# Layer norm behind a convolution: the sum of squares as one column per token block, and the first operand sum moved to half-way

### Which function is being tuned?

```python
def layer_norm(x, g, b):
    mu = jnp.mean(xf, axis=-1, keepdims=True)
    var = jnp.mean(jnp.square(xf - mu), axis=-1, keepdims=True)
    y = (xf - mu) * lax.rsqrt(var + EPS)
    return (y * g + b)

def conformer_conv(h, w_in, dw, dw_b, ln_g, ln_b, w_out):
    a, g = jnp.split(h @ w_in, 2, axis=-1)
    u = a * jax.nn.sigmoid(g)
    u = depthwise_conv(u, dw, dw_b)          # 31 taps along the tokens
    u = layer_norm(u, ln_g, ln_b)            # over 1024 channels
    return jax.nn.silu(u) @ w_out            # 1024 x 1024
```

### Which lines change?

The squares are no longer added on GpSimd nor summed with a matrix of ones. For each block and each of the five token blocks a matmul with the squares as the stationary side and one column of ones as the moving side adds into one column of a 128 x 5 PSUM tile (a small product with the identity opens that group). Root and reciprocal act on 128 x 5. VectorE multiplies the identity by these columns (`rdiag`, 128 x 640), and five matmuls of ones with these diagonals spread the values over all partitions. The load of the root's activation table is put ahead of the squares. Three `modulation` steps come before the column sums, two behind them, three behind the spreading. The columns of the last adaLN group are turned after product 1 and not before it. VectorE multiplies four blocks, does the first row sum, multiplies the other four, then the small adaLN operations, then the other three row sums.

```diff
@@ -456,6 +456,8 @@
 
             return (1, 4, 3, 6, 5, 7)[(out_step(mt, product) - 1) % 6]
 
+        LN_SCALED = 2 * KD + 1
+
         def row_done(l, k):
 
             return 28 * l + out_step(k % 4, 3 if k < 4 else 4)
@@ -501,6 +503,7 @@
         wdiag = scratch[:, 0:2 * NT * P].rearrange("p (c t n) -> p c t n", c=2, t=NT)
         xout = slot_span(0, NT * D).rearrange("p (t n) -> p t n", t=NT)
         gate_row = slot(14).rearrange("p (c n) -> p c n", c=2)
+        rdiag = scratch[:, 2 * HEADS * QK:2 * HEADS * QK + T].rearrange("p (t n) -> p t n", t=NT)
         sq_sum = scratch[:, 0:T]
         sq_one = [scratch[:, T:2 * T], scratch[:, 2 * T:3 * T]]
 
@@ -632,7 +635,7 @@
                             sp.wait_ge(ev("o_t"), NT)
                             sp.wait_ge(ev("pv_mm"), len(GROUP_END))
                         else:
-                            sp.wait_ge(ev("ln_d"), 4 * KD)
+                            sp.wait_ge(ev("ln_d"), LN_SCALED + KD)
                         sp.wait_ge(ev("coef"), DELTA[l])
                         for c, src in enumerate((modT[:, l, 24:24 + KD, 0], delta[:, l, :])):
                             sp.dma_start(shift_rows[2 * l + c].rearrange("(k p) -> p k", p=P), src,
@@ -787,6 +790,8 @@
                                          5: row_sum[:, 0, i, :], 6: row_sum[:, 1, i, :], 7: row_sum[:, 2, i, :]}[product]
                                 last = pe.matmul(PS[:, out_bank(mt, product), 0:SEG], left, right, start=(i == 0), stop=(i == 3))
                             last.then_inc(ev("wo_mm"), 1)
+                        if l == 1 and q == 0 and product == 1:
+                            mod_columns(5)
 
             pe.wait_ge(ev("params_in"), 16 * NPARAM)
             last = pe.transpose(PS[:, 5, 0:P], vrow[:, 0, :], ident)
@@ -1335,17 +1340,24 @@
             for j in range(KD):
                 ln_sums(cv, j, 2, "conv_v", conv_ops(j + 1))
             pe.wait_ge(ev("conv_v"), conv_ops(KD))
-            for n in range(6):
+            for n in range(3):
                 modulation(5 * KD + n)
-            for m in range(KD // 2):
-                pe.wait_ge(ev("conv_p"), adds(KD) + m + 1)
-                for b, c0, c1 in ((0, 0, SAMPLE), (5, CTX0, SPAN)):
-                    last = pe.matmul(PS[:, b, 0:c1 - c0], ones, cv2[:, 2 * m, c0:c1],
-                                     start=(m == 0), stop=(m == KD // 2 - 1))
-                last.then_inc(ev("ln_mm"), 1)
-                if m % 2 == 1:
-                    modulation(5 * KD + 6 + m // 2)
-            mod_columns(5)
+            pe.matmul(PS[:, 4, 0:NT], ident, scT[:, 0, 2:2 + NT], start=True, stop=False)
+            for k in range(KD):
+                pe.wait_ge(ev("ln_sq"), k + 1)
+                for t in range(NT):
+                    c0 = t * P if t < ST else CTX0
+                    last = pe.matmul(PS[:, 4, t:t + 1], cv2[:, k, c0:c0 + P], ones[:, 0:1],
+                                     start=False, stop=(k == KD - 1 and t == NT - 1))
+            last.then_inc(ev("ln_mm"), 1)
+            for n in range(3, 5):
+                modulation(5 * KD + n)
+            pe.wait_ge(ev("ln_d"), LN_SCALED)
+            for t in range(ST):
+                pe.matmul(quad(0)[:, t, :], ones, rdiag[:, t, :], start=True, stop=True)
+            pe.matmul(quad(2)[:, 0, :], ones, rdiag[:, ST, :], start=True, stop=True).then_inc(ev("ln_mm"), 1)
+            for n in range(5, 8):
+                modulation(5 * KD + n)
             project_out(1, lambda i: cvn[:, i, :], lambda i: cvn[:, 4 + i, :])
             moe(1)
 
@@ -1748,17 +1760,18 @@
                     if n == pool_taps(j) // 2 and j + 1 < KD:
                         sigmoid(j + 1)
                         diagonal_taps(j + 1)
+            act.activation(tick[:, 3:4], eps, ACT.Sqrt)
             for k in range(KD):
                 act.wait_ge(ev("ln_d"), 2 * (k + 1))
                 act.activation(cv2[:, k, :], cv[:, k, :], ACT.Square).then_inc(ev("ln_sq"), 1)
 
-            act.wait_ge(ev("ln_mm"), KD + KD // 2)
-            act.activation(PS[:, 0, :], PS[:, 0, :], ACT.Sqrt, bias=eps, scale=1.0 / CONV)
-            act.activation(PS[:, 5, 0:CONTEXT], PS[:, 5, 0:CONTEXT], ACT.Sqrt, bias=eps, scale=1.0 / CONV) \
-                .then_inc(ev("ln_sq"), 1)
-            mod_rows(5)
+            act.wait_ge(ev("ln_mm"), KD + 1)
+            act.activation(ss[:, 1, 0:NT], PS[:, 4, 0:NT], ACT.Sqrt, bias=eps, scale=1.0 / CONV).then_inc(ev("ln_sq"), 1)
+            act.activation(tick[:, 3:4], eps, ACT.Silu)
             for k in range(KD):
-                act.wait_ge(ev("ln_d"), 2 * KD + 2 * (k + 1))
+                if k == 4:
+                    mod_rows(5)
+                act.wait_ge(ev("ln_d"), LN_SCALED + k + 1)
                 act.activation(cvn[:, k, :], cvn[:, k, :], ACT.Silu,
                                bias=vecT[:, 1, V_LNB + k:V_LNB + k + 1],
                                scale=vecT[:, 1, V_LNG + k:V_LNG + k + 1]).then_inc(ev("ln_sq"), 1)
@@ -2078,14 +2091,18 @@
                     dve.wait_ge(ev("sq_add"), (KD - 1) * l + n - 1)
                 tt(sq_sum, sq_sum, sq_one[n % 2], ALU.add).then_inc(ev("sq_add"), 1)
 
-            def row_sums(l, x1, x2):
-
-                first, second = slice(0, SEG), slice(SEG, T)
+            first, second = slice(0, SEG), slice(SEG, T)
+
+            def first_sum(l, x1):
+
                 if l == 0:
                     dve.wait_ge(ev("ot_v"), NT)
                 else:
                     dve.wait_ge(ev("ln_sq"), KD + 1 + 4)
                 tt(row_sum[:, 0], x1[:, :, second], x1[:, :, first], ALU.subtract).then_inc(ev("x_sum"), 1)
+
+            def other_sums(l, x1, x2):
+
                 if l == 0:
                     dve.wait_ge(ev("o_c"), 6)
                     dve.wait_ge(ev("pool_done"), 4)
@@ -2126,7 +2143,8 @@
                 add_square(l, KD - 1)
 
             halves = oT.rearrange("p (i a) t -> p a i t", a=2)
-            row_sums(0, halves[:, 1], halves[:, 0])
+            first_sum(0, halves[:, 1])
+            other_sums(0, halves[:, 1], halves[:, 0])
             add_out(0)
 
             def moe(l):
@@ -2403,17 +2421,26 @@
                                              in1=cv[:, k, c0:c1], op0=ALU.mult, op1=ALU.add).then_inc(ev("ln_d"), 1)
             dve.wait_ge(ev("ln_sq"), KD + 1)
             dve.wait_ge(ev("ln_d"), 2 * KD)
-            dve.reciprocal(PS[:, 0, :], PS[:, 0, :])
-            link(dve.reciprocal(PS[:, 5, 0:CONTEXT], PS[:, 5, 0:CONTEXT]))
-            for k in range(KD):
-                tt(cvn[:, k, 0:SAMPLE], cv[:, k, 0:SAMPLE], PS[:, 0, :], ALU.mult).then_inc(ev("ln_d"), 1)
-                tt(cvn[:, k, SAMPLE:T], cv[:, k, CTX0:SPAN], PS[:, 5, 0:CONTEXT], ALU.mult).then_inc(ev("ln_d"), 1)
-                if k == 2:
-                    mod_bias(5)
-                    dve.wait_ge(ev("mod_c"), MODC + 6)
-                    coef(3)
-                    shift_delta(1)
-            row_sums(1, cvn[:, 0:4, :], cvn[:, 4:8, :])
+            link(dve.reciprocal(ss[:, 1, 8:8 + NT], ss[:, 1, 0:NT]))
+            tt(rdiag, bc(ident.unsqueeze(1), [P, NT, P]), bc(ss[:, 1, 8:8 + NT].unsqueeze(2), [P, NT, P]), ALU.mult) \
+                .then_inc(ev("ln_d"), 1)
+            dve.wait_ge(ev("ln_mm"), KD + 2)
+
+            def scaled(k):
+
+                tt(cvn[:, k, 0:SAMPLE], cv[:, k, 0:SAMPLE], PS[:, 0, :], ALU.mult)
+                tt(cvn[:, k, SAMPLE:T], cv[:, k, CTX0:SPAN], PS[:, 2, 0:CONTEXT], ALU.mult).then_inc(ev("ln_d"), 1)
+
+            for k in range(4):
+                scaled(k)
+            first_sum(1, cvn[:, 0:4, :])
+            for k in range(4, KD):
+                scaled(k)
+            mod_bias(5)
+            dve.wait_ge(ev("mod_c"), MODC + 6)
+            coef(3)
+            shift_delta(1)
+            other_sums(1, cvn[:, 0:4, :], cvn[:, 4:8, :])
             add_out(1)
             moe(1)
 
@@ -2631,10 +2658,6 @@
                     if i >= 1:
                         pool.wait_ge(ev("conv_p"), 1 + i)
                     pool.tensor_tensor(acc, acc, prod[:, i % PRODS, :], ALU.add).then_inc(ev("conv_p"), 1)
-            for m in range(KD // 2):
-                pool.wait_ge(ev("ln_sq"), 2 * m + 2)
-                pool.tensor_tensor(cv2[:, 2 * m, :], cv2[:, 2 * m, :], cv2[:, 2 * m + 1, :], ALU.add) \
-                    .then_inc(ev("conv_p"), 1)
             pool.wait_ge(ev("mod_mm"), 48)
             for q in range(2):
                 weight_sums(1, q)
```

### What did one profiled run look like?

How to read it: one execution, slowest core, us unless ns; L and a number is a source line. 1 busy time by engine, 2 the same in 40 slices (tenths; PEclk the granted TensorE clock), 3 DMA queues, 4 the chain that set the end, 5 groups by cost and what they waited for, 6 DMA issues and landing times.

```text
span 1298.2 us, 20841 instructions
## 1 busy us (share of the span) xinstructions
PE 1179.0 (91%) x6709; PEld 745.4 (57%) x6710; DVE 605.4 (47%) x1381; ACT 381.2 (29%) x786; POOL 420.7 (32%) x617
## 2 busy tenths in 40 slices
PE   6999998989999679999876899999799599999994
PEld 4666797656567445555443666666377355555542
DVE  3120253678676612222111649999785522222226
ACT  2120037656512401111111336665523111111111
POOL 0300010350000024444332449988600144444430
PEclk9999999979999879999998899999899799999997
DMA  9776551010042899999997951110863899999977
GB/s 376 251 290 247 198 195 34 3 66 1 1 98 114 310 372 417 423 423 422 424 423 287 317 185 65 65 66 33 263 206 119 334 380 411 363 419 423 422 282 280
DMA packets 106986, 324.84 MB, mean 250 GB/s; under 512 B 22709, under 2 KB 56475, under 8 KB 84387
## 3 DMA queue, kind: packets, MB, share of 16 engines
q1 hardware_dynamic: 88720, 290.52, 58.0%
q0 software_dynamic: 12144, 21.91, 4.8%
q10 hardware_dynamic: 6051, 11.45, 2.4%
HBM read 314.01 MB, written 26.58 MB: 262 GB/s over the span
## 4 chain that ended last, share of the span: by engine, by line
PE 66%; DMA 13%; SPq 7%; DVE 7%; issue 3%; ACT 3%; POOL 1%; ACTq 0%; POOLq 0%; DVEq 0%
PE PS L1153 13%; PE PS L1297 10%; PE PS L832 9%; PE PS L788 9%; PE PS L1175 6%; SPq L609 3%; DMA ring<-in_ada_w 3%; PE PS L1022 3%; PE PS L1138 3%; PE PS L721 2%; SPq L612 2%; DMA ring<-in_moe_w_down 2%; DMA ring<-in_moe_w_up 2%; DMA arena<-in_moe_w_up 2%; DVE arena L1784 2%
## 5 line engine op out<-in xcount | busy, mean ns | idle before, releaser
L1784 DVE TENSOR_TENSOR arena<-arena,PS 128x128 f32<-128x128 f32 (+3 forms) x109 | 40.2, 385 | 273.9 <-ACT arena L1675 272.7
L1297 PE MATMUL PS<-arena,ring 128*128 128x320 f32 x512 | 141.9, 438 | 4.9 <-issue 4.0
L832 PE MATMUL PS<-ring,arena 128*128 128x256 f32 (+1 forms) x640 | 143.0, 377 | 1.7 <-ACT arena L1487 1.7
L2633 POOL TENSOR_TENSOR arena<-arena 128x655 f32<-128x655 f32 x91 | 129.8, 1426 | 42.8 <-ACT arena L1747 29.7
L1153 PE MATMUL PS<-arena 128*64 128x256 f32 x1152 | 133.2, 382 | 8.5 <-DMA arena<-in_moe_w_up 7.5
L1153 PE MATMUL PS<-ring,arena 128*64 128x256 f32 x1056 | 126.3, 391 | 9.5 <-DMA ring<-in_moe_w_up 7.8
L832 PEld LDWEIGHTS PS<-ring,arena 128*128 128x128 f32 x640 | 116.7, 193 | 28.7 <-issue 14.5
L788 PE MATMUL PS<-arena,ring 128*128 128x320 f32 x448 | 123.8, 439 | 5.1 <-ACT arena L1762 4.8
L1297 PEld LDWEIGHTS PS<-arena,ring 128*128 128x128 f32 x512 | 97.9, 192 | 49.1 <-issue 10.5
L2385 DVE SCALAR_TENSOR_TENSOR PS<-arena,vecT,PS 128x655 f32<-128x655 f32 x124 | 112.1, 904 | 4.2
L788 PEld LDWEIGHTS PS<-arena,ring 128*128 128x128 f32 x448 | 86.2, 193 | 42.7 <-issue 7.6
(11 more groups left out here) (356 smaller groups left out, 1563.1 us busy)
## 6 DMA issues: line engine op xcount, KB each, us to landing
arena<-in_moe_w_up SPq DMA_DIRECT2D x68, 1024.0 KB, 14.6
ring<-in_moe_w_up SPq DMA_DIRECT2D x60, 1024.0 KB, 14.5
ring<-in_ada_w SPq DMA_DIRECT2D x42, 1024.0 KB, 9.6
arena<-in_moe_w_down SPq DMA_DIRECT2D x34, 1024.0 KB, 17.3
ring<-in_moe_w_down SPq DMA_DIRECT2D x30, 1024.0 KB, 16.0
arena<-y_rows ACTq DMA_DIRECT2D x10, 1024.0 KB, 8.8
ring<-in_od_w_in SPq DMA_DIRECT2D x16, 512.0 KB, 6.3
ring<-in_ev_w_in SPq DMA_DIRECT2D x7, 1024.0 KB, 15.9
```

Source lines behind the costliest of these rows:

```text
L832: last = pe.matmul(z_bank(i)[:, 0:n], hT[:, k, t * P:t * P + P], w[:, k, 0:n], start=(k == 0), stop=(k == KD - 1))
L1297: last = pe.matmul(PS[:, 2 * a + n, 0:SEG], w[:, k, a, :], hT[:, k, n * SEG:(n + 1) * SEG], start=(k == 0), stop=(k == KD - 1))
L1784: return dve.tensor_tensor(out, a, b, op)
L2633: pool.tensor_tensor(acc, acc, prod[:, i % PRODS, :], ALU.add).then_inc(ev("conv_p"), 1)
```

### How long did it take before?

| what | value |
|---|---|
| time, median of 3 (range) | 1301.87 us (1301.01 to 1303.36) |
| the profiled execution: its time, its span | 1299.99 us, 1298.2 us |
| busy over the span: TensorE, VectorE, ScalarE, GpSimd | 91%, 47%, 29%, 32% |
| mean subtracted on VectorE | 912.94 to 919.52 us |
| squares on ScalarE | 913.87 to 920.29 us |
| last matmul that sums squares ends | 923.82 us |
| two roots on ScalarE, 128x512 and 128x128 | 923.86 to 924.77 us |
| two reciprocals on VectorE, 3.37 and 0.90 us | 924.81 to 928.99 us |
| first multiplication by the reciprocal begins | 929.02 us |
| first matmul of the projection begins | 931.01 us |
| TensorE busy without a break | from 938.28 us to beyond the projection |
| weight sums on GpSimd, 2.3 to 2.4 us each, one of 3.60 | 924.93 to 940.34 us, then one at 947.28 |

### What did the forecast say?

It took a chain through TensorE, ScalarE and VectorE, then VectorE's order of work, as the bound: multiplying 0.7 us earlier, row sums 0.8 later, projection about 0.6 later, giving 1302.5 us, range 1299.2 to 1305.2.

### Did it help?

The kernel now needs 1.1% more time.

The changed kernel takes 1317.92 us (median of 4, 1317.26 to 1319.39) beside 1302.0 us of the kernel before, run on the same chip: the ratio is 1.0114, with a 95% interval of 1.0094 to 1.0134. It is slower by about 16 us. The profiled execution has a span of 1315.8 us, against 1298.2.

What follows compares the result with a forecast made beforehand.

Steps and rivals of the forecast that it cites:

- The price of the column sums: Sums of squares on TensorE: 80 added instructions at 0.12 us each, running from 915.6 to about 925.3.
- The terms written for it: Start of multiplying: sums end about 925.3, root and reciprocal 0.5, diagonals 0.8, spreading 1.3; near 928.3 instead of 929.0.
- the terms for the end of the row sums: Multiplying 0.7 us earlier, SiLU wait about 0.95, another about 0.3: row sums end near 945.2, 0.8 later than before.
- The price of a row sum: Layer norm on VectorE: four row sums taken at 8.48 us, ending at 944.42, with no slack there.
- The bank: Product 5 starts over 2 us earlier, but product 6 waits until about 947.4; projection ends about 0.6 us later.
- The way to slower: Some 3 us pause before product 6 lowers the clock; matmuls cost 2.5 us more, giving 1305.2; slower by over 0.2%: 0.17.
- The early row sum: Half-way through multiplying, VectorE waits about 0.95 us for the fourth SiLU, and about 0.3 us before the other sums.

### Why was the prediction wrong?

The forecast was 1302.5 us, practically no change, and the kernel took 1317.92. The main cause of the measured outcome is two losses in one stage that add up.

The larger one is a collision of VectorE and GpSimd. GpSimd's weight sums wait for the last adaLN step. The change puts three of these steps behind the spreading of the reciprocals, so the weight sums start 2.8 us behind VectorE's first multiplication (936.84 and 934.05) and not 4.1 us ahead of it (924.93 and 929.02). They now run beside VectorE's small adaLN instructions and late row sums, whose operands lie in SBUF as theirs do, and the two engines hold each other up. With all eight adaLN steps ahead of the sums of squares the weight sums started at 920.09, and the three late row sums took 4.29 us instead of 8.58.

The smaller one is the clock: the 80 one-column matmuls take TensorE down to 1.2 GHz while it is busy. That makes everything behind them later, the weight sums too (they start 12 us later than before; with 96 columns they started at 930.70, 6 us later). But VectorE's work moved with them, and the lag of 2.8 us stayed, so the clock is not what makes the engines collide.

The stage from the last sums for the mean to the first matmul of the router took 82.99 us before and 97.07 after the change. With the moving side widened to 96 columns it became 6.0 us shorter; with the weight sums cut to a few columns it became 10.0 us shorter; with both it took 81.2 us, 1.8 less than before the change. About 2.7 of the 10.0 us are a wait that the kernel before has as well (an estimate: 8.48 us for its four row sums, against 5.8 us undisturbed), so some 7.3 us of the collision and 6.0 of the clock belong to the change, and about 1 us of its 14.1 us has no name.

1. The price of the column sums. The prediction took 0.12 us per instruction from ten such instructions later in the kernel and got 9.6 us for 80. This is the first step that failed. Those ten ran at a granted clock of 1.00; in the run of 80, which began at 915.3, the clock fell from 1.00 to 0.50 between 918 and 919, and the sums took 14.1 us. At full clock, with 96 columns each, they took 9.06 us: the count and the unit price were about right for a clock that the kernel did not get. Multiplying started at 934.05 and not near 928.3. (The terms written for it, 925.3 and 0.5, 0.8 and 1.3, make 927.9; the terms for the end of the row sums make 0.55 us later and not 0.8. Neither slip matters here.) With 96 columns, multiplying started 17.2 us behind the sums for the mean, against 17.6 before the change: a gain of 0.4 us, where the prediction had 0.7.

2. The price of a row sum. The four had taken 8.48 us, and the prediction counted 2.12 us each as VectorE's own work. Alone one takes 1.43 to 1.49 us; the rest was waiting for GpSimd. This is the second step that failed, and the larger one. The prediction did have the weight sums start six microseconds later, as they did with the clock at its full level, but took that as harmless: it asked only whether they would be ready in time, and put the wait of VectorE beside them at nothing. The two small instructions and the late row sums took 1.27, 2.37 and 8.58 us, 12.2 together, against 0.17, 0.16 and 4.30 us, 4.6 together, with the weight sums cut.

3. The bank. The prediction said that an early product 5 would be given back in a wait for the bank ahead of product 6. That mechanism held: TensorE did products 1, 5 and 2 and then stood idle 7.67 us until VectorE had freed the bank. The prediction had 3 us, as it had the row sums end at 945.2 and not at 955.85.

4. The clock behind the pause. The way to slower that the prediction named was a clock that falls in that pause and costs 2.5 us. It happened: 0.50 from 953 to 963, of which 5 us were matmuls. From the start of product 6 to the router 50.0 us passed, against 47.6 before. It was named as a risk to the sum and left out of it, and it is the small part.

5. The early row sum. The prediction charged it with about 1.2 us of waiting for SiLU. The wait of 1.04 us is there, but the order alone in the kernel before took 1300.01 us against 1299.99: it costs nothing, because the late row sums then fall behind GpSimd's work.

The balance of the 14.1 us: 5.5 by the late start of the multiplying (23.0 against 17.6 us from the sums for the mean), 6.4 on VectorE from there to the end of the row sums (21.8 against 15.4), and 2.4 by the clock behind the pause, less 0.2 between the end of the row sums and product 6 (2.2 against 2.4 us, with its start before the change reckoned at 946.8).

That VectorE and GpSimd exclude each other is read from the durations. Row sums, with two SBUF inputs, took 3.6 us beside a weight sum and 1.48 alone, while the multiplications, with one input in PSUM, took 3.27 us for eight with GpSimd at work (in the kernel before with its order of work changed alone) or not (with the weight sums cut). The Trainium skill, page "SBUF — State Buffer", section "SBUF: two separate sides", says that the two engines share a pair of ports as an exclusive lock, which the one that starts first holds for its whole instruction; it counts VectorE's instructions with two SBUF inputs among those concerned, against a GpSimd instruction that reads SBUF. The trace agrees: in the changed kernel a VectorE instruction on 128x8 elements that began together with a weight sum at 945.05 took 2.37 us, and the weight sum 2.35.

### What carries over to other kernels?

A sum over partitions with the data as the stationary side and one moving column kept TensorE busy in the profile here and still lost it the clock; 96 moving columns were faster than one (80 instructions in 9.06 us against 14.13). A mean duration on VectorE can hold waits for GpSimd: look at minimum and maximum before it is used as a price. When work moves, follow each engine that is released by it, and ask not only when its result is needed but whose instructions it will now stand beside. A loss that shows in a late start need not come from what made the start late: the clock made both engines' work 6 us later, and they collided just as much without that.

### What was not expected of the hardware?

A busy share of 1.00 did not keep the clock: with one column moved per matmul it went from 1.00 to 0.50 within the sums (918 to 919 in the changed kernel) and came back between 932 and 933, with the wider matmuls of the adaLN steps, which had begun at 929.33. With 96 columns it stayed at 1.00. The Trainium skill, page "TensorE: Matmul & The Clock Gate", Part 1, has the gate set by how busy the array has been recently. Read with TensorE's busy share in the profile, that would have kept the clock at 1.00 here; the measurement decides: at a busy share of 1.00 the clock fell to 0.50. Between one column and 96 nothing was tried.

The exclusion of VectorE and GpSimd goes both ways: in the changed kernel weight sums that take 2.35 us alone took 3.5 to 3.6, about the same length as the row sums beside them. A VectorE instruction on 128x8 elements took 2.37 us where it takes 0.16.
